# Summing the modulation chunks over partitions: a turned and reduced copy with one small product, or fp32r row sums with a turn on TensorE

**Trace summary.** The page is one execution under the profiler, slowest core; times in us unless marked ns, Lnnn a source line. Parts: engine busy times, 40 slices in busy tenths (PEclk is TensorE's granted clock), DMA queues, the critical chain, the costliest instruction groups (busy, mean ns, idle before and its releaser), DMA issues.

```text
span 2632.3 us, 34679 instructions
## 1 busy us (share of the span) xinstructions
PE 2546.0 (97%) x11418; PEld 2044.0 (78%) x11418; DVE 1681.0 (64%) x2484; ACT 972.1 (37%) x1637; POOL 101.4 (4%) x163
## 2 busy tenths in 40 slices
PE   4899999999999999999999999999999999999997
PEld 2688888777777887888878888877777778788886
DVE  3655577888888666543355556778889765633333
ACT  2422222545454433222232222245454443322222
POOL 0000010000000000000000000101000000000000
PEclk9999999999999999999999999999999999999998
DMA  6355466222222334543325556722232233233332
GB/s 226 117 162 159 147 204 209 77 80 84 80 84 84 96 120 120 160 127 99 95 86 156 160 161 185 223 81 81 80 88 84 84 89 95 81 97 98 97 94 92
DMA packets 469951, 311.93 MB, mean 119 GB/s; under 512 B 11047, under 2 KB 447529, under 8 KB 468872
## 3 DMA queue, kind: packets, MB, share of 16 engines
q1 hardware_dynamic: 445260, 227.69, 29.6%
q0 software_dynamic: 19584, 75.51, 8.5%
q10 hardware_dynamic: 5052, 8.02, 1.0%
HBM read 306.13 MB, written 5.05 MB: 118 GB/s over the span
## 4 chain that ended last, share of the span: by engine, by line
PE 72%; DVE 12%; issue 10%; ACT 4%; ACTq 2%; DVEq 0%
PE bank L1219 22%; PE bank L1221 22%; PE bank L1220 22%; DVE conv_part L1012 3%; ACT w_hi L396 2%; DVE w_lo L685 1%; DVE ada_acc L795 1%; PE bank L1406 1%; ACTq L448 1%; DVE rstd L696 1%; DVE scaled L707 1%; PE bank L1240 1%; PE bank L1245 1%; DVE h_lo L716 1%; PE bank L1241 1%
## 5 line engine op out<-in xcount | busy, mean ns | idle before, releaser
L685 DVE TENSOR_TENSOR w_lo<-w_raw,w_hi 128x1024 fp32r<-128x1024 f32 (+1 forms) x434 | 522.5, 1204 | 595.4 <-ACT w_hi L396 594.8
L1219 PE MATMUL bank<-h_hi,w_hi 128*128 128x512 f32 x2112 | 842.3, 399 | 14.0 <-DVE scaled L920 10.4
L1221 PE MATMUL bank<-h_hi,w_lo 128*128 128x512 f32 x2112 | 826.3, 391 | 0.0
L1220 PE MATMUL bank<-h_lo,w_hi 128*128 128x512 f32 x2112 | 825.3, 391 | 0.0
L396 ACT ACTIVATE w_hi<-w_raw 128x1024 fp32r<-128x1024 f32 (+1 forms) x434 | 451.5, 1041 | 840.1 <-PE bank L1221 798.5
L1219 PEld LDWEIGHTS bank<-h_hi,w_hi 128*128 128x128 f32 x2112 | 398.1, 188 | 110.0 <-issue 29.1
L1221 PEld LDWEIGHTS bank<-h_hi,w_lo 128*128 128x128 f32 x2112 | 398.0, 188 | 85.4
L1220 PEld LDWEIGHTS bank<-h_lo,w_hi 128*128 128x128 f32 x2112 | 398.5, 189 | 78.2 <-issue 0.5
L1012 DVE SCALAR_TENSOR_TENSOR conv_part<-glu,conv_taps,conv_part 128x512 f32<-128x512 f32 x464 | 318.9, 745 | 0.0
L1219 PE MATMUL bank<-s_hi,w_hi 128*128 128x512 f32 x704 | 274.6, 390 | 0.0
L1221 PE MATMUL bank<-s_hi,w_lo 128*128 128x512 f32 x704 | 273.9, 389 | 0.0
(11 more groups left out here) (181 smaller groups left out, 2597.7 us busy)
## 6 DMA issues: line engine op xcount, KB each, us to landing
w_raw<-in_ffn_w_in SPq DMA_DIRECT2D x176, 512.0 KB, 3.8
ada_raw<-in_ada_w POOLq DMA_DIRECT2D x128, 512.0 KB, 4.7
w_raw<-in_w_mix_in SPq DMA_DIRECT2D x112, 512.0 KB, 3.7
w_raw<-in_ffn_w_out SPq DMA_DIRECT2D x64, 512.0 KB, 3.8
w_raw<-in_ffn_w_out SPq DMA_DIRECT2D x32, 384.0 KB, 3.3
w_raw<-in_w_mix_out SPq DMA_DIRECT2D x18, 512.0 KB, 3.8
ada_first<-in_ada_w POOLq DMA_DIRECT2D x8, 1024.0 KB, 24.4
w_raw<-in_w_attn_branch SPq DMA_DIRECT2D x16, 512.0 KB, 3.6
```

The source lines that it names most:

```text
L685: dve.tensor_tensor(wlo[slot][:, 0:n, :], raw[slot][:, 0:n, :], whi[slot][:, 0:n, :].bitcast(F32), ALU.subtract).then_inc(w_lo[slot], 1)
L1219: pe.matmul(acc, wh, hi[:, k0 + k, :], start=first and k == 0, stop=False)
L1220: pe.matmul(acc, wh, lo[:, k0 + k, :], start=False, stop=False)
L1221: mm = pe.matmul(acc, wl, hi[:, k0 + k, :], start=False, stop=last and k == n - 1)
```

**Timings so far.**

- median of 3 runs: 2635.68 us (2634.06 to 2636.99)
- the profiled execution: 2634.06 us, span 2632.3 us
- TensorE busy: 2546.0 us, 97%
- weight loads of TensorE busy: 2044.0 us, 78%
- VectorE busy: 1681.0 us, 64%
- ScalarE busy: 972.1 us, 37%
- granted clock of TensorE: 0.992

**Computes.**

```python
c_act = jax.nn.silu(c)                     # (1, 1024)
for l in range(2):
    mod = c_act @ ada_w[l] + ada_b[l]      # (1, 9 * 1024)
    sh1, sc1, g1, sh2, sc2, g2, sh3, sc3, g3 = jnp.split(mod, 9, axis=-1)
    h = modulate(rms_norm(x, ffn1_norm[l]), sh1, sc1)      # h * (1 + scale) + shift
    x = x + 0.5 * g1[:, None, :] * swiglu(h, ffn1_w_in[l], ffn1_w_out[l])
    ...
```

**Change tried.** VectorE no longer turns and reduces the partial sums. It casts `ada_acc` to an fp32r part (`ada_acc_hi`) and subtracts that for a low part (`ada_acc_lo`). TensorE adds each part over the partitions by products with a one-hot row selector, 64 columns wide, for both halves of the chunk: four fp32r products that leave two rows of 512 in bank `O`. VectorE copies 64x512 of the bank into `mod_rows`, TensorE turns the rows to columns by four fp32 products (`mod_turn`, used before in the prologue alone), and VectorE adds the bias in one instruction instead of four on quarters of the partitions. In the input stage the sums stand where the group sum stood and the turn behind tile 5's last slab; in the output stage the turn stands behind the sixth slab. The two parts lie over `ada_raw0` and `ada_raw1`, and the loads of a new chunk's first four pieces wait for the sums on TensorE, where they waited for VectorE's reduction. `mod_rows` and `mod_turn` themselves are unchanged.

```diff
--- before.py
+++ after.py
@@ -23,7 +23,6 @@
 F32 = mybir.dt.float32
 F32R = mybir.dt.float32r
 ACT = mybir.ActivationFunctionType
-AX = mybir.AxisListType
 ALU = mybir.AluOpType
 
 P = 128
@@ -168,9 +167,9 @@
     mr0 = place[0]
     MR = at("mod_rows", [P, TOK], F32)
 
-    ACCT = at("ada_acc_turned", [P, D], F32, raw_at)
-    RED = at("ada_group_sums", [P, D // 32], F32)
-    SELG = at("group_select", [P, P], F32)
+    ACCH = at("ada_acc_hi", [P, D], F32R, raw_at)
+    ACCL = at("ada_acc_lo", [P, D], F32R, raw_at + 4 * KB)
+    SELR = at("row_select_r", [P, 64 + ROWS_MAX - 1], F32R)
     SEL = at("row_select", [P, 64 + ROWS_MAX - 1], F32)
     BT = at("bias_tile", [P, TOK], F32)
     ident = at("ident", [P, P], F32)
@@ -359,7 +358,7 @@
             for k in range(KT):
 
                 if k < 4:
-                    pool.wait_ge(sem("acc_parts"), seq)
+                    pool.wait_ge(sem("mod_summed"), seq + 1)
                 else:
                     pool.wait_ge(sem("ada_step"), seq * KT + (k - 3))
                 pool.dma_start(ada_raw[k % 4][:, :], w_ada[:, ds(layer * KT + k, 1), ds(m * D, D)].rearrange("p o f -> p (o f)"))\
@@ -368,7 +367,6 @@
         pool.wait_ge(sem("ada0_step"), KT)
         pool.wait_ge(sem("lam_dots"), 2 * DEPTH)
         pool.wait_ge(sem("br_ready"), HEADS)
-        pool.wait_ge(sem("mod_summed"), 1)
         for l in range(DEPTH):
             with pool.Fori(0, CHUNKS_IN[0]) as g:
                 ada_chunk(l, g + 2, l * NMOD + g)
@@ -799,11 +797,9 @@
         def chunk_parts(seq):
 
             dve.wait_ge(sem("ada_step"), (seq + 1) * KT)
-            dve.transpose(ACCT[:, :], ACC[:, :]).then_inc(sem("acc_turned"), 1)
-            dve.wait_ge(sem("acc_turned"), seq + 1)
-            dve.wait_ge(sem("mod_summed"), seq + 1)
-            dve.tensor_reduce(RED[:, :], ACCT[:, :].rearrange("p (b r) -> p b r", r=32), AX.X, ALU.add)\
-                .then_inc(sem("acc_parts"), 1)
+            dve.tensor_copy(ACCH[:, :], ACC[:, :]).then_inc(sem("acc_hi"), 1)
+            dve.wait_ge(sem("acc_hi"), seq + 1)
+            dve.tensor_tensor(ACCL[:, :], ACC[:, :], ACCH[:, :].bitcast(F32), ALU.subtract).then_inc(sem("acc_parts"), 1)
 
         def mod_rows(turn):
 
@@ -811,14 +807,11 @@
             dve.wait_ge(sem("mod_turned"), turn)
             dve.tensor_copy(MR[0:64, :], O[0:64, :]).then_inc(sem("mod_copied"), 1)
 
-        def chunk_columns(layer, hc, turn):
-
-            dve.wait_ge(sem("mod_summed"), turn + 1)
-            for q in range(4):
-                quarter = slice(q * 32, (q + 1) * 32)
-                ins = dve.tensor_tensor(MODC[quarter, ds(layer * (NMOD * KT) + hc * 4, KT)], O[quarter, q:D // 32:4],
-                                        PT[quarter, ds(layer * PC + PC_ADA + hc * 4, KT)], ALU.add)
-            ins.then_inc(sem("modc_ready"), 1)
+        def mod_columns(layer, hc, rows, turn):
+
+            dve.wait_ge(sem("mod_turned"), turn + 1)
+            dve.tensor_tensor(MODC[:, ds(layer * (NMOD * KT) + hc * 4, rows * 4)], O[:, 0:rows * 4],
+                              PT[:, ds(layer * PC + PC_ADA + hc * 4, rows * 4)], ALU.add).then_inc(sem("modc_ready"), 1)
 
         def scale_columns(l, k):
 
@@ -838,11 +831,7 @@
         dve.wait_ge(sem("ptp_ready"), 1)
         dve.tensor_copy(PT2[:, :], O[:, 0:2 * KT]).then_inc(sem("pt_ready"), 1)
         dve.wait_ge(sem("consts"), 4)
-        for q in range(4):
-            quarter = slice(q * 32, (q + 1) * 32)
-            ins = dve.tensor_copy(SELG[quarter, :].rearrange("r (q c) -> r q c", c=32),
-                                  ident[quarter, q * 32:(q + 1) * 32].unsqueeze(1).to_broadcast([32, 4, 32]))
-        ins.then_inc(sem("selg"), 1)
+        dve.tensor_copy(SELR[:, :], SEL[:, :]).then_inc(sem("selr"), 1)
 
         acc = ACC0[:, :]
         dve.wait_ge(sem("ca_ready"), 1)
@@ -870,8 +859,7 @@
             dve.wait_ge(sem("ptp_ready"), l + 2)
             dve.tensor_copy(PT[:, l * PC:(l + 1) * PC], TP[l][:, 0:PC]).then_inc(sem("pt_ready"), 1)
         mod_rows(0)
-        dve.wait_ge(sem("mod_turned"), 1)
-        dve.tensor_tensor(MODC[:, 0:2 * KT], O[:, 0:2 * KT], PT[:, PC_ADA:PC_ADA + 2 * KT], ALU.add).then_inc(sem("modc_ready"), 1)
+        mod_columns(0, 0, 4, 0)
         dve.wait_ge(sem("modc_ready"), 1)
         scale_columns(0, 0).then_inc(sem("ac_ready"), 1)
         shift_columns(0, 0)
@@ -939,11 +927,13 @@
                     with dve.Fori(0, chunks) as g:
                         seq = l * NMOD + CHUNK_SEQ[n_in] + g
                         for r in range(GROUP):
+                            if r == 5:
+                                mod_rows(seq + 1)
                             ffn_tile(g * GROUP + (r + PEELED), seq, GROUP_STEPS[r])
                             if r == 3:
                                 chunk_parts(seq)
                             if r == 5:
-                                chunk_columns(l + w, g * 2 + (0 if w else 4), seq + 1)
+                                mod_columns(l + w, g * 2 + (0 if w else 4), 2, seq + 1)
                 with dve.Fori(PEELED + chunks * GROUP, FT) as i:
                     ffn_tile(i)
                 if w and chunks:
@@ -964,6 +954,8 @@
                         p = l * PAIRS + PAIR0[n_out] + i * 3 + m // 2
                         if w == 0:
                             seq = l * NMOD + CHUNK_SEQ[n_out] + i
+                            if m == 5:
+                                mod_rows(seq + 1)
                             for k in OUT_STEPS[m][:1]:
                                 ada_step(seq, k)
                         if m % 3 == 2:
@@ -980,7 +972,7 @@
                             if m == 3:
                                 chunk_parts(seq)
                     if w == 0:
-                        chunk_columns(l, i * 2 + (4 + 2 * CHUNKS_IN[0]), seq + 1)
+                        mod_columns(l, i * 2 + (4 + 2 * CHUNKS_IN[0]), 2, seq + 1)
                 if w == 1:
                     continue
                 norm_units(l, 1, l * PAIRS + PAIR0["mix"], (-HD ** -0.5, 1.0))
@@ -1278,7 +1270,11 @@
 
             pe.wait_ge(sem("acc_parts"), turn)
             pe.wait_ge(sem("modc_ready"), turn)
-            pe.matmul(O[:, 0:D // 32], SELG[:, :], RED[:, :], start=True, stop=True).then_inc(sem("mod_summed"), 1)
+            for r in range(2):
+                one = SELR[:, ROWS_MAX - 1 - r:ROWS_MAX - 1 - r + 64]
+                pe.matmul(O[0:64, :], one, ACCH[:, r * TOK:(r + 1) * TOK], start=(r == 0), stop=False)
+                mm = pe.matmul(O[0:64, :], one, ACCL[:, r * TOK:(r + 1) * TOK], start=False, stop=(r == 1))
+            mm.then_inc(sem("mod_summed"), 1)
 
         def mod_turn(turn, rows):
 
@@ -1322,7 +1318,7 @@
         pe.wait_ge(sem("ada0_step"), KT)
         mod_sum(0, ACC0, 4)
         mod_turn(0, 4)
-        pe.wait_ge(sem("selg"), 1)
+        pe.wait_ge(sem("selr"), 1)
 
         pe.wait_ge(sem("sq_ready"), KT)
         for l in range(DEPTH):
@@ -1348,6 +1344,8 @@
                             ffn_tile(g * GROUP + (r + PEELED))
                             if r == 4:
                                 mod_sum_parts(seq + 1)
+                            if r == 5:
+                                mod_turn(seq + 1, 2)
                 with pe.Fori(PEELED + chunks * GROUP, FT) as i:
                     ffn_tile(i)
 
@@ -1362,6 +1360,8 @@
                         slab(l * PAIRS + PAIR0[n_out] + i * 3 + m // 2, m % 2, G[t][:, :], SHI, SLO,
                              k0, OUTG[g], g == 0, g == 2,
                              at={2: lambda: mod_sum_parts(seq + 1)} if w == 0 and m == 5 else {})
+                    if w == 0:
+                        mod_turn(seq + 1, 2)
                 if w == 1:
                     continue
```

**After the run.** New time over old: 1.0077, so slower.

The changed kernel takes 2654.19 us (median of 4 runs, 2653.51 to 2656.37); the kernel before takes 2634.87 us on the same chip (4 runs, 2630.96 to 2636.99). The ratio is 1.0077, 95% interval 1.0059 to 1.0094: slower by 19 us.

What follows compares the result with a forecast made beforehand. TensorE, full in the feed-forward stages, sets the time: 0.91 + 0.95 - 0.25 = 1.6 us per chunk, by 16 about 26 us, less 1.8 us of waits and 1 to 2 us at mix entries: about +23 us, 2658.5 us, range 2650 to 2666.

Steps and rivals of the forecast that it cites:

- Four sums at 0.91 us a chunk: Feed-forward stages, TensorE: four added fp32r products of 512 columns, starts 0.227 us apart, cost 0.91 us per chunk.
- The turn at 0.95 us: Feed-forward stages, TensorE: four fp32 products run as eight passes starting 0.11 us apart, adding about 0.95 us per chunk.
- The old group sum at 0.25 us: Feed-forward stages: removing the group sum's two passes, 16 times, gives TensorE back 0.25 us per chunk.
- 1.8 us of waits: Output stage: TensorE's waits for the reduction, up to 0.3 us each, 1.8 us over the program, mostly go.
- 1 to 2 us back: Two mix entries: last turn falls into TensorE's wait for VectorE, one column addition replaces four (0.68 us); saves 1 to 2 us.
- No new waits: Feed-forward stages: the 0.68 us row copy ends long before the slab behind which the turn stands, so no wait added.
- Later loads that change nothing: Weight loads of ada_raw start later, by less than their slack; no cost or gain counted.
- The other side: TensorE hides the short products; removed waits and VectorE's shorter chain win: same or slightly less, 2632 us; chances 0.04 same, 0.02 faster.

**Why the prediction was right, and which of its terms missed.**

The forecast was 2658.5 us, +23 us, from TensorE's added products in stages where TensorE is full. It came out at 2654.19 us, +19 us (15.5 to 25 us by the interval), and the main cause is the one named: TensorE got the work that VectorE did in its idle time. The larger part is the turn of the summed rows to columns. With the turn alone left out of the changed kernel it took 2633.68 us, no more than the kernel before; with row copy and turn alone added to the kernel before it took 2646.41 us, 12 us more. In the stretches that hold the sixteen chunks the turn is worth 17.8 us by the first and 16.5 us by the second, of 22.65 us that the change adds there. The rest is the sums, less what they replaced: with the two low products of each chunk left out the stretches were 7.28 us shorter, so four are worth 14.6 us, and what went gives back 9.7 us of it (14.6 less the 4.82 us that stay when the turn is out). By the starts of the products behind it, the old group sum with its waits delayed TensorE by 0.24 us in each of eight input chunks and by 0.65 to 0.78 us in each of eight output chunks, 7.9 us in all; starting the loads of the next chunk's pieces later is worth 1.4 us, as the kernel before shows with that alone.

- **Four sums at 0.91 us a chunk: right.** They start 0.227 us apart, 167.50 to 168.41 us, like the main products around them.
- **The turn at 0.95 us: too small.** It delays the main products by 1.19 us. The eight passes do start about 0.11 us apart ((1.05 - 0.25) / 7, with 0.25 us for the record of one), but the first started 0.32 us behind the last main product instead of 0.227, and the second main product behind them 0.34 us behind the first. The forecast priced the passes and not the seams on either side of them. Fourteen chunks at 0.24 us are 3.4 us. The Trainium skill, page "TensorE: Matmul & The Clock Gate", section "LDWEIGHTS (loading the stationary operand)", puts a weight load at columns over 1.2 in ns. For the 128 columns of a pass that is 107 ns, an estimate by that page; the rows are near it, as the passes start 0.11 us apart, whether they yield two columns, as here, or four, as in the prologue. A single weight load has a longer record, 188 ns, but the eight lie within 0.96 us and so overlap. That the weights set this distance is an inference; no run changed their width.
- **The old group sum at 0.25 us, and 1.8 us of waits: the waits were too small.** In the output stage the sum with its wait cost 0.65 us in the first chunk (1.10 us less two steps of 0.227 us) and up to 0.78 us in the others. Moved three weight tiles on, where VectorE's reduction has ended, the wait was gone and the eight output chunks were on average 0.53 us shorter: 4.2 us in all where 1.8 us were forecast. The forecast took the waits that the trace puts down to the reduction, 1.8 us in seven times, and these are only the gaps that show between busy records; the distance from start to start holds all of it. The waits of the weight load for the same product, in the same view of the kernel before, pointed to more (us, times):

```profile
  PEld bank L1281: 5.4, 8
```

- **1 to 2 us back where the output stage of a first feed-forward ends and the mixing stage begins: right in size, by one of its two reasons.** There the traces of the changed kernel and of the one before draw together by 0.9 us in each layer, since the last turn falls into time that TensorE waits anyway. The other reason, one column addition instead of four, gave little: with the turn added to the kernel before, which keeps the four, they draw together by 0.9 us as well, and with the turn left out of the changed kernel by 0.1 us. TensorE's waits about the first of these places, before and then changed, show where (us in total, times, longest):

```profile
PE bank L1240 <- issue: 0.5, 1, 0.5
PE bank L1240 <- DVE h_lo L716: 0.3, 1, 0.3
```
```profile
PE bank L1232 <- DVE h_lo L714: 0.3, 1, 0.3
```

The 0.5 us that TensorE stood idle, for which the profile names no engine, are filled.
- **No new waits: right. Later loads that change nothing: not quite.** The kernel before with only the later chunk loads took 2631.51 us against 2634.83 us, not longer. In its input stretches it was 1.4 us shorter, because the chunk loads then no longer go out together with a load of feed-forward weights for which ScalarE and, in the end, TensorE wait. The forecast had this term at nothing.
- **The other side, hidden products and a time of 2632 us: did not come**, as TensorE had no idle time there to hide them in (189.97 of 190 us busy before, 190.00 after).

The misses pull in opposite directions: the turn cost 3.4 us more than forecast, the waits that went were worth 2.4 us more, and the later loads 1.4 us where nothing was forecast. That a sum of 23 us met 22.65 us in the stretches is therefore luck in part. Why the medians differ by less than the stretches (19 against 22.65 us) is not shown: the profiled execution of the changed kernel was the slowest of its five, and the clock outside the chunks makes differences of that size between profiled executions, but the other executions have no trace. Why the kernel without the turn met fewer clock falls than the kernel before is open.

**What to carry to other kernels.**

Here a reduction in one engine's idle time cost little, and the same sums on the engine that is full cost their whole stream time: compare the busy share of the stage before moving a reduction, not the work saved. Idle time does not make work free where the full engine waits for its result: the old reduction cost 4.2 us of such waits, and issuing the sum three weight tiles later removed them with no new work. Price an insertion into a stream by the distance between the starts of the products around it, seams included, and price a wait in the same way. When a difference is a few microseconds, compare the start of the same instruction in both traces stage by stage; it separates the change from what happens elsewhere.

**What the hardware showed that was not expected.**

TensorE's clock fell to half for a few microseconds behind waits in the mixing stages and at the entries into the second feed-forward, and not in every execution behind the same one. In the kernel before, TensorE waited 2.26 us for VectorE's running sum at 2112 us, and the products behind the wait start 0.43 us apart instead of 0.227; TensorE's timeline there:

```profile
2112.63 1.15 PE L1263 MATMUL bank<-running_sum,inv_d 128*128 128x512 f32 x2 [2.26 <-DVE running_sum L1126]
2114.43 0.63 PE L1221 MATMUL bank<-ao_hi,w_lo 128*128 128x512 f32 x1
2114.86 0.63 PE L1219 MATMUL bank<-ao_hi,w_hi 128*128 128x512 f32 x1
```

In the changed kernel the same wait is as long, and the granted clock stays at 1.00 (TensorE's wait, then busy time and clock, 2136 to 2142 us):

```profile
PE bank L1255 <- DVE running_sum L1118: 2.3, 1, 2.3
```
```profile
2136.00:2142.00 6.00, 4.65 (x19) 3.53 (x20) 5.38 (x5) 3.57 (x6) 0.00 (x0) 1.00 0.29 86
```

One such fall is worth 1.3 to 1.6 us. Of four such places, all four showed it in the profiled execution of the kernel before, three in that of the changed kernel, one with the turn left out, two with the turn added, three with only the high sums, three with only the later loads, and one with the old sum moved; with four places that is up to 6 us, as much as a third of this change.
